# Both projection quarters of an inverse level ahead of its second product, none ahead of its first

**Profiler page.** The page is one execution under the profiler, slowest core; times in us unless marked ns, Lnnn a source line. Parts: engine busy times, 40 slices in busy tenths (PEclk is TensorE's granted clock), DMA queues, the critical chain, the costliest instruction groups (busy, mean ns, idle before and its releaser), DMA issues.

```text
span 3078.7 us, 41068 instructions
## 1 busy us (share of the span) xinstructions
PE 2916.8 (95%) x16556; PEld 2639.5 (86%) x16556; DVE 1425.7 (46%) x2025; ACT 987.5 (32%) x1640; POOL 167.4 (5%) x156
## 2 busy tenths in 40 slices
PE   7689999999998999997999999999999999999998
PEld 6568878878887877876999999999999989999998
DVE  3355556655554564554333343534333344433434
ACT  3233545444443543443121211421211233222222
POOL 2000111111111111110000000000000000000000
PEclk9689999999999999998999999999999999999999
DMA  6245334433342348454312212342122224322220
GB/s 208 71 135 161 116 96 127 126 105 110 97 137 89 107 137 134 143 195 170 98 61 68 68 55 67 126 121 68 55 68 65 60 74 143 93 71 82 70 80 34
DMA packets 361880, 314.80 MB, mean 102 GB/s; under 512 B 15653, under 2 KB 315762, under 8 KB 359714
## 3 DMA queue, kind: packets, MB, share of 16 engines
q1 hardware_dynamic: 361762, 313.20, 34.1%
HBM read 254.80 MB, written 58.36 MB: 102 GB/s over the span
## 4 chain that ended last, share of the span: by engine, by line
PE 51%; DVE 1%; ACT 1%; issue 0%; DMA 0%; DVEq 0%; POOL 0%; ACTq 0%; POOLq 0%
PE gate_ps L2985 6%; PE gate_ps L2987 6%; PE gate_ps L2986 6%; PE up_ps L2986 6%; PE up_ps L2987 6%; PE up_ps L2985 6%; PE down_ps L2986 5%; PE down_ps L2985 5%; PE down_ps L2987 5%; DVE w_in_sb L2979 0%; DVE h_lo L2901 0%; ACT h_hi L2778 0%; DVE w_in_sb L2879 0%; ACT w_hi L2759 0%; DVE w_in_sb L2923 0%
## 5 line engine op out<-in xcount | busy, mean ns | idle before, releaser
L2250 PE MATMUL pr_p<-hT_hi_p,w_hi_p 128*128 128x512 f32 x992 | 428.2, 432 | 38.5 <-ACT w_in_sb L1748 21.5
L2252 PE MATMUL pr_p<-hT_hi_p,w_lo_p 128*128 128x512 f32 x992 | 397.3, 400 | 0.0
L2251 PE MATMUL pr_p<-hT_lo_p,w_hi_p 128*128 128x512 f32 x992 | 394.8, 398 | 0.0
L2985 PE MATMUL gate_ps<-h_hi,w_hi 128*128 128x384 f32 (+1 forms) x1056 | 346.3, 328 | 17.9 <-DVE h_lo L2901 15.1
L2987 PE MATMUL gate_ps<-h_hi,w_lo 128*128 128x384 f32 (+1 forms) x1056 | 345.9, 328 | 0.0
L2986 PE MATMUL gate_ps<-h_lo,w_hi 128*128 128x384 f32 (+1 forms) x1056 | 345.8, 327 | 0.0
L2865 DVE TENSOR_TENSOR w_in_sb<-up_ps,w_in_sb 128x384 f32<-128x384 f32 (+1 forms) x132 | 70.6, 535 | 592.2 <-PE up_ps L2987 592.1
L2985 PE MATMUL up_ps<-h_hi,w_hi 128*128 128x384 f32 (+1 forms) x1056 | 344.0, 326 | 0.0
L2987 PE MATMUL up_ps<-h_hi,w_lo 128*128 128x384 f32 (+1 forms) x1056 | 343.9, 326 | 0.0
L2986 PE MATMUL up_ps<-h_lo,w_hi 128*128 128x384 f32 (+1 forms) x1056 | 343.9, 326 | 0.0
L2879 DVE TENSOR_TENSOR w_in_sb<-down_ps,w_in_sb 128x1024 f32<-128x1024 f32 x187 | 228.7, 1223 | 183.1 <-PE down_ps L2987 182.3
(11 more groups left out here) (380 smaller groups left out, 4793.7 us busy)
## 6 DMA issues: line engine op xcount, KB each, us to landing
w_in_sb<-in_w_in SPq DMA_DIRECT2D x100, 512.0 KB, 4.3
w_in_sb<-in_w_gate SPq DMA_DIRECT2D x66, 512.0 KB, 4.0
w_in_sb<-in_w_up SPq DMA_DIRECT2D x66, 512.0 KB, 5.2
w_in_sb<-in_w_down SPq DMA_DIRECT2D x33, 1024.0 KB, 4.8
stream_tiles<-w_in_sb SPq DMA_DIRECT2D x96, 256.0 KB, 2.5
w_in_sb<-stream_tiles SPq DMA_DIRECT2D x16, 1280.0 KB, 7.4
w_in_sb<-mixed_tiles SPq DMA_DIRECT2D x29, 512.0 KB, 4.6
w_in_sb<-in_w_in SPq DMA_DIRECT2D x5, 2048.0 KB, 15.9
```

Of the source, the lines that this page charges most:

```text
L2250: pe.matmul(out, w_h, x_h, start=start, stop=False)
L2251: pe.matmul(out, w_h, x_l, start=False, stop=False)
L2252: return pe.matmul(out, w_l, x_h, start=False, stop=stop)
L2985: pe.matmul(out, w_h, x_h, start=start, stop=False)
```

**Starting point.**

| what | value |
|---|---|
| time before, median of 3 | 3077.89 us |
| profiled execution, its own time | 3080.38 us |
| span of the profiled execution | 3078.7 us |
| TensorE matmul busy | 2916.8 us (95%), 16556 instructions |
| VectorE busy | 1425.7 us (46%) |
| ScalarE busy | 987.5 us (32%) |
| GpSimd busy | 167.4 us (5%) |
| TensorE busy from 330 to 1415 us | 1021.21 of 1085.00 us |
| granted TensorE clock from 330 to 1415 us | 0.97 of full speed |

**Task.**

```python
M = beta[..., :, None] * jnp.einsum('bnhid,bnhjd->bnhij', k, k) * dec_strict
T = M + jnp.eye(chunk, dtype=M.dtype)
rhs = jnp.concatenate([v * beta[..., None], k * (beta * jnp.exp(bcum))[..., None]], axis=-1)
sol = lax.linalg.triangular_solve(T, rhs, left_side=True, lower=True)
u, w = sol[..., :DV], sol[..., DV:]
...
def step(S, inp):
    u_c, w_c, a_c, qd, kd, gl = inp
    delta = u_c - jnp.einsum('bhik,bhkv->bhiv', w_c, S)
    o = jnp.einsum('bhik,bhkv->bhiv', qd, S) + jnp.einsum('bhij,bhjv->bhiv', a_c, delta)
    S = gl[..., None, None] * S + jnp.einsum('bhik,bhiv->bhkv', kd, delta)
    return S, o
```

**Patch.** Within a level, the quarter that stood ahead of the first product moves behind it, so that both quarters stand between the first and the second product. For level 0 the quarters up to number 9 were already issued by the line ahead of the loop. Behind the last level, `solve` had a quarter ahead of it, by its `upto(t, 21)`; that quarter is now issued ahead of the last level's product. Only TensorE's order changes; the other engines' code is the same.

```diff
                 for l in range(LV):
-                    upto(t, 9 + 2 * l)
                     if t >= 0:
                         level_lx(l, t)
                         if l == 0:
                             keys_state(t)
-                    upto(t, 10 + 2 * l)
+                    upto(t, 11 + 2 * l)
                     if t >= 0:
                         level_xlx(l, t)
                         if l == 0:
```

**After the run.** The edit cost 0.56% of the run time.

The changed kernel takes 3094.07 us (median of five, 3093.27 to 3097.68) against 3077.89 us: a ratio of 1.0056, interval 1.0041 to 1.0070. It is slower by some 16 us, clear of the noise, and just above the predicted range of 3070 to 3094 us.

The account below looks back on a forecast made before the run. TensorE was taken to bound the stretch where the sixteen prompt tiles' inverses run beside the projection. The solve's 11.5 us less 7 from merging gave 4 to 5 us more: 3082 us predicted, range 3070 to 3094.

Parts of the forecast that it names:

- The solve waits about 0.7 us in each of 16 tiles, 11 to 12 us: Behind the last level, VectorE's last subtraction loses its covering quarter: about 0.7 us open per tile, 11 to 12 us more.
- First products, each behind the second product of the level before, have 0.24 us of slack and hardly wait: At the next level's first product, VectorE's X is ready at 1108.96, TensorE free at 1109.20: almost no wait expected.
- Merging two quarters saves 8 to 9 us, of which about 7 stay: One slow fp32r start fewer per level, 0.09 us, 6 levels, 16 tiles; issue between fp32 groups may take a little back.
- The quarters can be moved without a wait of their own: Waits inside the moved projection quarters: no term or size given; only the first product's wait was said not to grow.
- Its own worst case: Release and weight load eat the 0.24 us; 80 first products wait some 0.15 us each, another 12 us; slower: 0.24.

**Why the prediction was wrong.**

The prediction called it no change (3082 us, a sum of +4 to 5 us); the kernel became slower by 0.56% by the ratio of the runs, 16 us by the medians. The main cause is a step that the prediction had, and sized about right: the solve behind the last level lost the quarter (six matmuls of projection work) that hid VectorE's last subtraction. Changing the last level alone made the kernel slower by 0.38% (0.24 to 0.52%), 11.7 us; putting only the last level back into the changed kernel left it at 1.0012 of the time before. What failed is the rest of the sum: the merging of two quarters into one run was to give back 7 us and gave about 1, and a wait inside the moved quarters, some 4 us in one of the prompt's 16 tiles, was put at nothing.

- *The solve waits about 0.7 us in each of 16 tiles, 11 to 12 us.* Right, in 15 of them. In tile 11 the solve starts 1.60 us after the start of the transposed half, which needs 0.81 us by itself: 0.79 us open, 0.65 of them up to the end of the subtraction (1127.50) and 0.14 from there to the solve's first matmul (1127.64). The solve of tile 13 waited 1.7 us already before the change and lost nothing by it. In tile 8, putting the last level back shortened the stretch from first product to solve by 0.67 us, 34.65 to 33.98; with the 0.08 us by which the step from the solve to its next quarter also grew (0.81 to 0.89), that is 0.75 a tile, some 11 us in 15 tiles.
- *First products, each behind the second product of the level before, have 0.24 us of slack and hardly wait.* Right in all but one of 80. In tile 11, X, which VectorE subtracts for them, was ready 0.27 us ahead of level 4's first product. By the table of waits they waited for it 2.4 us in two places before and 2.0 us in three after, the new one 0.8 us in tile 11; with the last levels and tile 14 put back, 75 of them still had no quarter ahead of them, this wait was 3.4 us in three places, and the time was 1.0001 of before (0.9992 to 1.0010): at most 3 us, 0.04 us for each of them, net of what the merging gave.
- *Merging two quarters saves 8 to 9 us, of which about 7 stay.* This step failed: the term was mis-sized. A run of twelve fp32r matmuls takes 2.82 to 2.85 us where two quarters took 1.47 each, so 0.09 to 0.12 us are indeed saved. But where the first product now follows the transposed half directly, that half takes 0.89 instead of 0.87 us and the first product 0.87 instead of 0.81: 0.08 us go back. Per tile 0.05 to 0.07 us were left, 1 us in all, and no gain could be timed. The prediction had read what it costs to begin fp32r work behind fp32 products, and took a little back for fp32 groups behind each other without reading it. It also counted one saved start in each of six levels, and there are five: level 3's first quarter stood behind two fp32r matmuls of the gating unit's norm and had no slow start, so in tile 8 the level's two quarters took 1.37 and 1.47 us before and 2.85 us as one run.
- *The quarters can be moved without a wait of their own.* This was left unsaid, priced at nothing, and failed. TensorE's quarters contain steps that wait for VectorE, and the change moved them earlier against VectorE's list. In tiles 14 and 15 the quarters between the products carry transposes of the second normalisation's rows, which VectorE scales first. In tile 14 TensorE now came to them too early and stood still until the scaling was done: 43.08 us instead of 38.35 from first product to solve. With that tile alone in the old order it took 38.34 us again, and the kernel's ratio fell from 1.0056 to 1.0032.

The sum by the profiles: 10.5 us net for the solve (as in tile 8, 0.62 us more from first product to solve and 0.08 behind it, in 15 tiles, the merging already taken off) and 4.1 us in tile 14 (4.7 less the 0.62 that it shares) make 14.6 us, of 14.9 found between the first transposes of the tiles and the last solve. That it fits so closely is partly chance: other stretches changed too, by -1.2 to +1.6 us each, and nearly cancel. The largest of them go with the granted clock: from the solve of tile 12 to the next tile's first product 38.23 us became 39.86 with the clock at 0.91 before and 0.87 after, and behind tile 10's 31.69 became 30.46 with 0.96 and 1.00. By the prediction's own sum, 11.5 us for the solve less 1 for the merging and 4 more for tile 14 would have been 14.5. Its own worst case, a wait at each first product, was to give 3094 us and did not occur; that 3094.07 was measured is chance.

**What to carry to other kernels.**

Independent work put between two dependent steps pays only for a step whose answer comes later than the engine's own next work. So take each place that loses its filler, set the end of the releasing instruction against the start that the engine could have, and count the steps that lose it altogether: here the last level, with no other half to hide behind, lost 0.7 us a tile. Then look at what the filler itself waits for in the slots where it is of another kind. And what a merge saves where fp32r work begins behind fp32 work has to be read on both sides: here the fp32 groups that came to stand next to each other took most of it back.

**What the runs showed of the hardware.**

The same stall did not always cost the same. In tile 14, 3.75 us passed from the start of a quarter of six matmuls to TensorE's next step, 2.11 of them idle by the rows, both in the changed kernel and in the one with only the last level put back. In the first the clock stayed at full behind it; in the second it fell to half. These are six microseconds just behind the stall, which ended at 1316.56 in the first and at 1305.80 in the second (the stretch and its length, busy time of PE, PEld, DVE, ACT and POOL, then the granted clock, DMA share and GB/s):

```profile
1317.00:1323.00 6.00, 6.00 (x43) 5.42 (x42) 2.24 (x5) 2.25 (x6) 1.30 (x1) 1.00 0.85 290
```
```profile
1306.00:1312.00 6.00, 6.00 (x29) 5.58 (x28) 1.72 (x4) 1.65 (x4) 0.00 (x0) 0.59 0.81 274
```

In the second each group of the level (its second product, L2405, the transposed half, L2409, the next first product, L2391) took nearly twice as long, and that tile 46.22 us instead of 43.08, with less waiting:

```profile
1308.19 1.80 PE L2405 MATMUL gb_p<-w_in_sb,XT_p 128*128 128x64 f32 x8
1309.78 1.91 PE L2409 MATMUL gb_p<-XT_p,w_in_sb 128*128 128x64 f32 x8
1311.49 1.92 PE L2391 MATMUL gb_p<-X_p,w_in_sb 128*128 128x64 f32 x8
...
1318.39 1.00 PE L2405 MATMUL gb_p<-w_in_sb,XT_p 128*128 128x64 f32 x8
```

The second product's group starts 1.59 us ahead of its successor there and 0.84 at full clock. The Trainium skill (TensorE: Matmul & The Clock Gate, Part 1) names two levels, 1.2 and 2.4 GHz. These two spacings agree with that; the 0.59 of the row is a mean over a stretch that begins at full clock. Why the clock fell in one and not in the other is not shown. How often it falls in this tile in the timed runs cannot be told from one profile of each kernel. It may be a part of the spread from 3077.7 to 3089.46 us that the kernel with the last level put back showed; that was not tested.
